# Hyena/mLSTM backbone on one core: filter units, first-norm modulation and late modulation rows are rescheduled

## The diff under test

TensorE now computes four modulation pairs (first norm's shift and scale, 16 tiles) instead of six; the first gate's 8 tiles join the rows on VectorE, which become 128. A norm's coefficients are split: `scales` (shift, scale) and `gates`, each with its own semaphore. In the prologue `taps(u + 1)` stands before `spectrum(u)`, the MLP's second layer is no longer behind a modulation half, each unit takes one modulation pair between its two spectra, the filter's sums are left in PSUM until the end, and SyncE issues all loads without waits, with filter inputs laid out per unit. The tokens' addition of positions moves from unit 2 to unit 1. In the down projections of the first two feed-forwards the four late tiles become eight, one after each block's step.

```diff
-ADA_PAIRS = 6
-ADA_FIRST = 24
+ADA_PAIRS = 4
+ADA_FIRST = 16
 ADA_TILES = 144 - ADA_FIRST
...
+        def rb_bank(n):
+
+            return 6 if n else 4
+
...
-            sp.dma_start(w3aug[0:FILT + 1, :], dram["w3aug"]).then_inc(s_w3, 16)
-            sp.dma_start(edecay[:], dram["log_decay"].to_broadcast([P, 4096])).then_inc(s_decay, 16)
+            def filter_unit(u):
+                sp.dma_start(w3aug[0:FILT + 1, u], dram["w3aug"][u]).then_inc(s_w3[u], 16)
+                sp.dma_start(edecay[:, u].rearrange("p d c -> p (d c)"),
+                             dram["log_decay"][u].to_broadcast([P, 1024])).then_inc(s_decay[u], 16)
+
+            filter_unit(0)
             sp.dma_start(dft_f[:], dram["dft_f"]).then_inc(s_fdft, 16)
             sp.dma_start(ones[:], dram["ones"]).then_inc(s_const, 16)
             sp.dma_start(ident[:], dram["ident"]).then_inc(s_const, 16)
-
-            sp.wait_ge(f_pe, PE_F["taps1"])
+            filter_unit(1)
             sp.dma_start(h[:], dram["tokens"]).then_inc(s_tok, 16)
-            sp.wait_ge(f_pe, PE_F["im1"])
             sp.dma_start(pos[:], dram["pos"]).then_inc(s_pos, 16)
-            sp.wait_ge(f_pe, PE_F["sums1"])
+            filter_unit(2)
+            filter_unit(3)
             load_w(0)
-            sp.wait_ge(f_pe, PE_F["im2"])
             load_w(1)
             load_pairs(2, 22)
             load_w(46)
...
                 if n == 0:
                     act.wait_ge(ada_mods, 2)
                 else:
-                    act.wait_ge(mods_ready, n)
+                    act.wait_ge(scales_ready, n)
                 for k in range(KT):
                     act.wait_ge(tn_ready, 8 * n + k + 1)
...
             def windows(u):
 
-                e0 = u // 2 * 2048 + u % 2 * 512
-                e = edecay[:, e0:e0 + 2048 - u % 2 * 512].rearrange("p (d c) -> p d c", c=1024)[:, :, 0:512] \
-                    if u % 2 == 0 else edecay[:, e0 - 512:e0 + 1536].rearrange("p (d c) -> p d c", c=1024)[:, :, 512:]
+                act.wait_ge(s_decay[u], 16)
+                e = edecay[:, u]
                 act.activation(e, e, ACT.Exp).then_inc(f_act, 1)
                 act.wait_ge(f_act, ACT_F[f"decay{u}"])
                 if u > 0:
...
                         last = act.activation(window[:, dr, t], e[:, dr], ACT.Exp, scale=col("neg_t", t))
                 last.then_inc(f_act, 1)
 
-            act.wait_ge(s_decay, 16)
             windows(0)
             for u in range(4):
                 o, c = u // 2, u % 2
...
                 act.activation(fsq[:], fk[:], ACT.Square).then_inc(f_act, 1)
                 if u < 3:
                     windows(u + 1)
+                if u == 3:
+                    squares(0, ALLC, range(4, KT))
                 act.wait_ge(f_pe, PE_F[f"re{u}"])
                 act.activation(kst[:, o, 0:2, c * 512:c * 512 + 512], ps[:, 6:8, :], ACT.Copy).then_inc(f_act, 1)
+                if u == 3:
+                    root(0, ALLC)
                 act.wait_ge(f_pe, PE_F[f"im{u}"])
                 act.activation(kst[:, o, 2:4, c * 512:c * 512 + 512], ps[:, 6:8, :], ACT.Copy).then_inc(f_act, 1)
-                act.wait_ge(f_pe, PE_F[f"sums{u}"])
-                act.activation(rnorm[:, o, c * 4:c * 4 + 4], ps[:, 0, 0:4], ACT.Copy).then_inc(f_act, 1)
                 if u == 2:
                     squares(0, ALLC, range(0, 4))
                     split_w(0)
-                if u == 3:
-                    squares(0, ALLC, range(4, KT))
-            act.wait_ge(f_act, ACT_F["sums3"])
-            act.activation(rnorm[:], rnorm[:], ACT.Sqrt, bias=col("eps_filt")).then_inc(f_act, 1)
+            act.wait_ge(f_pe, PE_F["sums3"])
+            act.activation(rnorm[:].rearrange("p o c -> p (o c)"), ps[:, 5, 16:32], ACT.Sqrt,
+                           bias=col("eps_filt")).then_inc(f_act, 1)
 
...
-            def ada_tile(c, i=0):
+            def ada_tile(c, i=0, per=4):
 
                 s = c % 2
-                dve.wait_ge(adaw_loaded[s], 16 * (c // 2 + 1) + 32 * i)
+                dve.wait_ge(adaw_loaded[s], 16 * (c // 2 + 1) + 8 * per * i)
                 if c > 0:
-                    dve.wait_ge(adaw_used, 2 * c - 1 + 8 * i)
+                    dve.wait_ge(adaw_used, 2 * c - 1 + 2 * per * i)
                 for cd in range(2):
                     dve.scalar_tensor_tensor(ada_w[:, s] if cd else ada_prod[:], ada_w[:, s], 1.0, cond_bc[:, cd],
                                              ALU.mult, ALU.mult,
-                                             accum_out=mod_cols[:, bass.ds(2 * (ADA_FIRST + c) + cd + 8 * i, 1)]
+                                             accum_out=mod_cols[:, bass.ds(2 * (ADA_FIRST + c) + cd + 2 * per * i, 1)]
                                              ).then_inc(adaw_used, 1)
 
-            def coefs(n):
+            def biased(t, n):
+
+                m = mods[:, t:t + n, :]
+                b = col("ada_b", t, n).rearrange("p (a b) -> p a b", b=1).to_broadcast([P, n, 2])
+                return dve.tensor_tensor(m, m, b, ALU.add)
+
+            def scales(n):
 
                 if n == 0:
                     dve.wait_ge(ada_mods, ADA_PAIRS)
                 else:
-                    dve.wait_ge(adaw_used, 48 * n)
-                    m = mods[:, 24 * n:24 * n + 24, :]
-                    b = col("ada_b", 24 * n, 24).rearrange("p (a b) -> p a b", b=1).to_broadcast([P, 24, 2])
-                    dve.tensor_tensor(m, m, b, ALU.add).then_inc(mods_ready, 1)
-                    dve.wait_ge(mods_ready, n)
+                    dve.wait_ge(adaw_used, 2 * (24 * n + 16 - ADA_FIRST))
+                    biased(24 * n, 16).then_inc(scales_ready, 1)
+                    dve.wait_ge(scales_ready, n)
                 g = col("norm_g", 8 * n, 8).rearrange("p (a b) -> p a b", b=1).to_broadcast([P, KT, 2])
                 dve.scalar_tensor_tensor(coef_a[:, n], mods[:, 24 * n + 8:24 * n + 16, :], 1.0, g,
-                                         ALU.add, ALU.mult).then_inc(coef_ready, 1)
+                                         ALU.add, ALU.mult).then_inc(coef_a_ready, 1)
+
+            def gates(n):
+
+                dve.wait_ge(adaw_used, 2 * (24 * n + 24 - ADA_FIRST))
+                biased(24 * n + 16, 8).then_inc(gates_ready, 1)
+                dve.wait_ge(gates_ready, n + 1)
                 dve.tensor_scalar(coef_g[:, n], mods[:, 24 * n + 16:24 * n + 24, :], 1.0 if n % 3 == 1 else 0.5,
-                                  None, ALU.mult).then_inc(coef_ready, 1)
+                                  None, ALU.mult).then_inc(coef_g_ready, 1)
 
             def norm(n, cols, final=False):
...
                 dve.wait_ge(rb_ready, n + 1)
+                rb = rb_bank(n)
                 if not final:
-                    dve.wait_ge(coef_ready, 2 * n + 2)
+                    dve.wait_ge(coef_a_ready, n + 1)
 
...
-                def rest(late=()):
-                    for c in late:
-                        ada_tile(c)
-                    if o < 5:
-                        coefs(o + 1)
+                def rest(c0=None):
                     loops = 0 if o == 4 else (nb - 3) // 2
                     if loops:
                         with dve.Fori(0, loops) as i:
                             step(0, i)
+                            if c0 is not None:
+                                ada_tile(c0, i, 2)
                             step(1, i)
+                            if c0 is not None:
+                                ada_tile(c0 + 1, i, 2)
                     for b in range(2 * loops, nb - 2):
                         step(b)
-                    dve.wait_ge(coef_ready, 2 * o + 2)
+                    if o < 5:
+                        scales(o + 1)
+                    if o != 1:
+                        gates(o)
+                    dve.wait_ge(coef_g_ready, o + 1)
                     for m in range(KT):
...
                 ffn_in(f, cols, first, c0, n_ada)
-                rest(range(c0 + 4 * NFI, c0 + 4 * NFI + 4) if n_ada == NFI else ())
+                rest(c0 + 4 * NFI if n_ada == NFI else None)
...
                 if u == 0:
                     ada_copy(0)
+                    ada_bias(0)
                 if u < 3:
-                    ada_bias(2 * u)
-                    ada_copy(2 * u + 1)
+                    ada_copy(u + 1)
                 dve.wait_ge(f_act, ACT_F[f"squares{u}"])
                 dve.tensor_tensor(fsq[:, 0], fsq[:, 0], fsq[:, 1], ALU.add).then_inc(f_dve, 1)
                 dve.wait_ge(f_dve, DVE_F[f"half{u}"])
+                if u < 3:
+                    ada_bias(u + 1)
                 dve.tensor_tensor(fsq[:, 0, 0], fsq[:, 0, 0], fsq[:, 0, 1], ALU.add).then_inc(f_dve, 1)
-                if u < 3:
-                    ada_bias(2 * u + 1)
-                if u == 2:
+                if u == 1:
                     dve.wait_ge(s_tok, 16)
                     dve.wait_ge(s_pos, 16)
                     for m in range(KT):
...
```

(109 more changed lines are left out.)

## What the kernel has to compute

```python
D_MODEL = 1024; SEQ = 256; CTX_LEN = 256; DEPTH = 2; D_FF = 2816
def ada_chunks(cond, w, b):                      # 9 x 1024 columns a layer
    return jnp.split(jax.nn.silu(cond) @ w + b, N_MOD, axis=-1)
def ada_pre(h, g, shift, scale):
    return rms_norm(h, g) * (1.0 + scale) + shift
def swiglu(u, w_in, w_out):
    gate, val = jnp.split(u @ w_in, 2, axis=-1)
    return (jax.nn.silu(gate) * val) @ w_out
# hyena_filters(...): a small two-layer MLP with sin, then
    h = h * window
    k = jnp.concatenate([fwd, jnp.zeros((HY_ORDER, 1, d), f32), bwd], axis=1)
    return k * lax.rsqrt(jnp.sum(k * k, axis=1, keepdims=True) + 1e-12)
# hyena_mixer(...):
    k_freq = jnp.fft.rfft(k, axis=1)
# reference(...), per layer l (the context rows likewise):
    h_lat = x + pos_embed_2d(n_lat, x.shape[-1], x.dtype)[None]
    m_lat = [m[:, None, :] for m in ada_chunks(c, ada_w[l], ada_b[l])]
    h_lat = h_lat + 0.5 * m_lat[2] * swiglu(ada_pre(h_lat, norm_g[l, 0], m_lat[0], m_lat[1]),
                                            ffn_w_in[l, 0], ffn_w_out[l, 0])
    u_lat = ada_pre(h_lat, norm_g[l, 1], m_lat[3], m_lat[4])     # the mixer, with gate m_lat[5]
    ...                                                          # second feed-forward: m_lat[6..8]
```

## Baseline

| what | before |
|---|---|
| timed runs, median (range) | 2142.89 us (2141.02 to 2143.49) |
| the profiled execution: its own time / its span | 2142.82 us / 2141.1 us |
| mean granted TensorE clock | 0.982 of full speed |
| TensorE (PE) busy | 2045.5 us, 96% |
| VectorE (DVE) busy | 1200.0 us, 56% |
| ScalarE (ACT) busy | 652.8 us, 30% |
| DMA over the span | 272.55 MB, mean 127 GB/s |
| the chain that ended last | PE 86%, DVE 7%, ACT 3%, DMA 2% |
| one modulation tile on VectorE (L723, two passes) | 120 tiles, 2 × 1219 ns |
| `w_lo` of one block (L701) | x172, mean 2291 ns |

### One profiled run, no edit

One profiled execution on the slowest core, in us unless ns is written; L12 is line 12 of the kernel. 1 busy time (PEld: TensorE's weight loads), 2 busy tenths in 40 slices (PEclk: granted clock), 3 DMA queues, 4 the chain that ended last, 5 costly groups with the idle time before them and its releaser, 6 DMA issues.

```text
span 2141.1 us, 25318 instructions
## 1 busy us (share of the span) xinstructions
PE 2045.5 (96%) x9780; PEld 1609.6 (75%) x9780; DVE 1200.0 (56%) x1606; ACT 652.8 (30%) x669; POOL 83.9 (4%) x153
## 2 busy tenths in 40 slices
PE   6789999999998999999989999999999999799999
PEld 2358888786885676888868688888866667398998
DVE  2566767537556757676753776423373235765445
ACT  2342222224222214222212422222244344444333
POOL 0000000000000000000000000000000000100000
PEclk9899999999999999999999999999999998899999
DMA  6625555422221012555542165322311213034553
GB/s 214 258 66 190 196 196 187 147 98 79 93 84 59 1 63 87 196 196 196 177 157 98 59 206 186 118 98 98 127 70 64 74 60 128 20 119 149 185 177 118
DMA packets 47079, 272.55 MB, mean 127 GB/s; under 512 B 5229, under 2 KB 5869, under 8 KB 22893
## 3 DMA queue, kind: packets, MB, share of 16 engines
q1 hardware_dynamic: 27870, 195.21, 25.7%
q0 software_dynamic: 19152, 76.55, 10.8%
HBM read 270.69 MB, written 1.05 MB: 127 GB/s over the span
## 4 chain that ended last, share of the span: by engine, by line
PE 86%; DVE 7%; ACT 3%; DMA 2%; issue 1%; DVEq 0%; ACTq 0%; POOLq 0%
PE ps L1243 24%; PE ps L1244 24%; PE ps L1245 24%; PE ps L1520 3%; PE ps L1530 2%; PE ps L1236 2%; DMA ada_raw<-ada_stream_dram 1%; DVE tn L778 1%; PE ps L1592 1%; DVE act_lo L764 1%; PE ps L1439 1%; PE ps L1675 1%; DVE w_lo L701 1%; PE ps L1578 1%; ACT w_hi L374 1%
## 5 line engine op out<-in xcount | busy, mean ns | idle before, releaser
L1243 PE MATMUL ps<-act_hi,w_hi 128*128 128x512 f32 (+1 forms) x2728 | 990.4, 363 | 31.7 <-DVE act_lo L831 16.0
L1244 PE MATMUL ps<-act_lo,w_hi 128*128 128x512 f32 (+1 forms) x2728 | 982.8, 360 | 0.0
L1245 PE MATMUL ps<-act_hi,w_lo 128*128 128x512 f32 (+1 forms) x2728 | 982.4, 360 | 0.0
L701 DVE TENSOR_TENSOR w_lo<-w_raw,w_hi 128x2048 fp32r<-128x2048 f32 x172 | 394.0, 2291 | 516.7 <-ACT w_hi L374 516.7
L1243 PEld LDWEIGHTS ps<-act_hi,w_hi 128*128 128x128 f32 x2728 | 518.8, 190 | 127.3 <-DVE act_lo L764 13.8
L1245 PEld LDWEIGHTS ps<-act_hi,w_lo 128*128 128x128 f32 x2728 | 518.8, 190 | 77.1
L1244 PEld LDWEIGHTS ps<-act_lo,w_hi 128*128 128x128 f32 x2728 | 519.1, 190 | 75.7 <-issue 1.0
L374 ACT ACTIVATE w_hi<-w_raw 128x2048 fp32r<-128x2048 f32 x172 | 329.0, 1913 | 643.6 <-PE ps L1245 643.6
L723 DVE SCALAR_TENSOR_TENSOR ada_prod<-ada_w,cond_bc 128x1024 f32<-128x1024 f32 x120 | 146.3, 1219 | 11.4 <-DMA ada_w<-ada_rows_dram 11.4
L723 DVE SCALAR_TENSOR_TENSOR ada_w<-ada_w,cond_bc 128x1024 f32<-128x1024 f32 x120 | 146.3, 1219 | 0.0
L417 ACT ACTIVATE silu_g<-ps 128x1024 f32<-128x1024 f32 (+1 forms) x44 | 40.5, 920 | 307.3 <-PE ps L1245 307.3
(11 more groups left out here) (198 smaller groups left out, 1163.1 us busy)
## 6 DMA issues: line engine op xcount, KB each, us to landing
w_raw<-w_stream_dram SPq DMA_DIRECT2D x172, 1024.0 KB, 4.8
ada_w<-ada_rows_dram POOLq DMA_DIRECT2D x120, 512.0 KB, 3.8
ada_raw<-ada_stream_dram POOLq DMA_DIRECT2D x12, 1024.0 KB, 7.2
bd<-bd_dram SPq DMA_DIRECT2D x4, 768.0 KB, 6.2
edecay<-log_decay_dram SPq DMA_DIRECT2D x1, 2048.0 KB, 20.7
h<-tokens_dram SPq DMA_DIRECT2D x1, 2048.0 KB, 8.7
wg<-wg_dram SPq DMA_DIRECT2D x3, 512.0 KB, 4.8
w3aug<-w3aug_dram SPq DMA_DIRECT2D x1, 1040.0 KB
```

What stands on the lines that cost most here:

```text
L701: dve.tensor_tensor(w_lo[:, g % 2, :], w_raw[:, g % 2, :], w_hi[:, g % 2, :].bitcast(F32), ALU.subtract).then_inc(w_lo_done, 1)
L1243: pe.matmul(out, wh, xh, start=start, stop=False)
L1244: pe.matmul(out, wh, xl, start=False, stop=False)
L1245: return pe.matmul(out, wl, xh, start=False, stop=stop)
```

## A guess before measuring

The prediction took TensorE's waits in the prologue and at the start of two down projections as what the change touches. It summed 2143 − 23 − 17 = 2103 us, 8 times in 10 between 2088 and 2117.

## Measured

Faster: a run takes 1.2% less time than it did.

| what | before | after |
|---|---|---|
| timed runs, median (range) | 2142.16 us (2141.02 to 2143.49) | 2116.25 us (2113.75 to 2118.29) |
| ratio to before, 95% interval | | 0.9876 [0.9864, 0.9888] |
| the profiled execution: its own time / its span | 2142.82 / 2141.1 us | 2115.98 / 2114.3 us |
| mean granted TensorE clock | 0.982 | 0.979 |
| VectorE busy | 1200.0 us | 1217.2 us |

The kernel became 26 us faster; 40 were forecast. The clearest way to split the gain is to read when the first norm's row matmul (`rms_rows`), and that of every later norm, starts in each trace.

A forecast was written before the change was run, and what follows sets the result against it.

The forecast's parts named there:

- down projections of the first two feed-forwards: Start of two down projections: with the late modulation tiles spread, both TensorE waits (5.3 and 7.5 us) go, gaining 17 us.
- The prologue, predicted 23 us: Prologue: net gain of 23 us, the first norm tile starting near 103 us instead of 125.9 us.
- The second MLP layer no longer behind a load: 9 us: Prologue: the second MLP product waits only for its sine, no longer for the first modulation load, worth 9 us.
- Loads: 12 of 15 us back, 3 us kept: Prologue: two later modulation loads hold the chain 6.7 and 8.3 us; 12 us come back, 3 stay through shared bandwidth.
- Unit boundaries: 3 us given back: Prologue: VectorE holds the next unit's taps behind the modulation pair's bias, a loss of some 3 us.
- Two dropped pairs: 5 us: Prologue: two dropped modulation pairs, their turns and the warming matmuls beside them give about 5 us.
- The chain from unit 2 to unit 3: Prologue: squares, a weight split, taps, then slow spectrum matmuls, 5.8 us, stay as before.
- The strongest way to slower: Down projections: each of 16 spread tiles finds its load late and holds the next block, giving about 2150 us; slower 0.02.

## Afterwards

### Why the prediction was right in direction and forecast 40 us where 26 came

**The main cause, shown.** The larger part of the gain, 16 of 26 us, comes from the down projections of the first two feed-forwards. Before, four modulation tiles of 2.4 us each on VectorE, with their waits for loads, stood ahead of the third block's operands, and TensorE waited 5.3 and 7.5 us and then ran its next nine to eleven matmuls at half clock. With only this part of the change put into the kernel before, it took 2126.8 us against 2142.8, 16.0 us less, and TensorE was busy 46.7 of 46.7 us in the stretch where it had been busy 41.4. The prediction said 17 us; between the norms of the changed kernel's trace it is 17.2. The eight added tiles cost nothing that shows, as forecast: the two feed-forwards took 372.4 and 372.7 us with eight tiles spread in each, and 372.5 and 372.4 with four.

**The prologue, predicted 23 us, measured 10.5.** This is the step that failed, and not by its size alone: up to unit 3's first spectrum, where all its terms lie, only 2.6 us were won, and the rest came from a part that the sum did not have. Three marks in the traces, in us:

| start of | before | changed | with filler in the waits |
|---|---|---|---|
| unit 0's first spectrum | 32.7 | 28.5 | 28.5 |
| unit 3's first spectrum | 105.5 | 102.9 | 92.0 |
| the first norm's row matmul | 124.7 | 114.2 | 103.0 |

The parts of the forecast, each against the traces:

- *The second MLP layer no longer behind a load: 9 us.* Unit 0's taps start at 16.5 us instead of 23.8: 7.3 us. The sine was ready at 9.9 us, but sixteen filler matmuls stood ahead of the second layer until 12.4. At unit 0's first spectrum 4.3 us are left, since unit 1's taps now stand ahead of it.
- *Loads: 12 of 15 us back, 3 us kept.* This term was too large from the start. The 15 us were the time of two loads in the chain of waits; TensorE ran other matmuls, filler among them, during most of it and waited only 3.7 us for loads behind unit 0's first spectrum in the kernel before. After the change it waits 1.1 + 4.1 us at the second pair, whose last load is on the chain for 15.9 us. With tokens, later filter units and weights held until that pair had landed, the pair caused no wait at all, so the shared bandwidth was the reason, as the prediction said; it was larger than the 3 us given. Holding them moved the wait to unit 2's own weights (4.3 us), so the kernel took 2113.8 us, 2.5 less with overlapping ranges.
- *Unit boundaries: 3 us given back.* They were 0.9 + 1.5 and 0.9 + 4.1 us, 7.5 together; the positions' addition (68.3 to 71.0 us on VectorE), which the change moved ahead of the windowing of unit 2's taps, is part of the last. Moving the bias behind the next unit's taps on VectorE brought the kernel from 2116.3 to 2109.5 us, and about 4 us of this can be followed in the trace from that place on.
- *Two dropped pairs: 5 us.* Not measured by itself. From unit 0's first spectrum to unit 3's, where this term, the loads and the boundaries were to give 14 us together, the kernel took 72.8 us before and 74.5 after, so 1.7 us more.
- *The clock: left out.* The sum reckoned all matmuls of the units before unit 3 at full pace. The change had dropped the filler matmuls between the units, and the granted clock read 0.50 to 0.66 in several stretches between 34 and 106 us. The taps of units 2 and 3 took 7.2 us each where 3.7 is full pace. With filler in those same waits the clock read 1.00 throughout, the way from unit 0's first spectrum to unit 3's took 63.5 us instead of 74.5, and the kernel took 2108.1 us instead of 2116.3. This is the largest term that was missing: 10.9 of the 20.4 us by which the units fell short of 23. The other 9.5 lie in the loads, the boundaries, the dropped pairs and the second layer; they were not separated further.
- *The chain from unit 2 to unit 3 (squares, a weight split, the windowing of unit 3's taps) "stays".* It did: TensorE waited 9.0 us ahead of unit 3's first spectrum, and 7.2 before. But the tail behind it, for which the prediction had no term, won 7.9 us (11.3 instead of 19.2 us from unit 3's first spectrum to the row matmul), because squares, root and square sums now run beside the spectra. With the tail alone in its old order the kernel took 2126.0 us instead of 2116.3.

So two errors offset each other in part: the reordered units gave 2.6 us, far less than 23, and the tail gave 7.9 us that the sum had no term for. That is luck: the measured 2116.3 us lies just inside the stated range of 2088 to 2117 us (one of its four runs took 2118.3), and with the tail's old order the kernel lay outside. With filler the units give 13.5 us and the tail 8.2, so that the first norm tile starts at 104.2 us; that this is near the forecast 103 is a coincidence of the same two errors.

The Trainium skill, "TensorE: Matmul & The Clock Gate", section "Why this matters for your kernels", advises against idle gaps between bursts of matmuls, since the clock drops behind them. The trace agrees: behind the wait of 4.1 us the next matmuls ran at 0.50, and with the gaps filled they did not. On the loads, "DMA: Bandwidth & Descriptors", section "Queues, rings and completion order" of the Trainium skill, says that a DMA engine takes turns between the queues that have work. The traces fit: between 15 and 60 us a 1 MB modulation load took 5.9 us (median) in the kernel before and 10.7 us in the changed one, where SyncE's queue moved 7.2 MB beside it instead of 3.3.

**The strongest way to slower** did not occur: none of the spread tiles held a block, and TensorE's waits for `act_lo` in that stage are gone.

What stays open: how much of the prologue would be won by filler, bias and load order together was not tried, and what the dropped fifth and sixth modulation pairs gave was not measured by itself. The filler won 11.2 us up to the first norm in its trace and 8.1 us of the kernel's time; in that trace the mLSTM sublayer took 3.6 us longer, and whether it does so in every run is not known.

### What to carry to other kernels

Work that an off-path engine has slack for should be spread over the slack block by block: four tiles at the head of each of two stages cost 16 us together, and the same tiles and four more cost nothing that shows between the blocks. The time of a load in the chain of waits is not what its engine waits for it: here 15 us stood in the chain for 3.7 us of waiting. When filler matmuls are dropped and waits remain, price the next matmuls at both clock levels, since what is lost behind a wait can exceed the wait (3.5 us in unit 2's taps behind 0.9 + 1.5 us of waiting). And when all loads are issued at once, ask which one is needed first: with the tokens ahead of them in the queue and held back, unit 2's own weights kept TensorE waiting for 4.3 us.

### What the runs showed of the hardware that was not expected

The clock fell also where TensorE hardly waited. With the bias moved, these are stretches of 2 us (columns as above) around the timeline shown for that kernel:

```profile
38.00:40.00 2.00, 2.00 (x7) 0.86 (x4) 1.60 (x2) 0.00 (x0) 0.53 (x1) 0.55 0.98 311
40.00:42.00 2.00, 2.00 (x6) 0.93 (x5) 1.97 (x4) 0.00 (x0) 0.00 (x0) 1.00 0.99 403
42.00:44.00 2.00, 1.67 (x12) 1.22 (x10) 1.86 (x5) 1.02 (x1) 0.00 (x0) 1.00 1.02 418
44.00:46.00 2.00, 2.00 (x11) 1.40 (x12) 2.00 (x2) 1.02 (x1) 0.00 (x0) 1.00 0.94 389
46.00:48.00 2.00, 2.00 (x4) 0.77 (x3) 0.04 (x1) 1.97 (x3) 0.00 (x0) 0.66 0.82 344
48.00:50.00 2.00, 2.00 (x4) 0.81 (x3) 0.00 (x0) 2.00 (x4) 0.00 (x0) 0.50 0.37 156
```

Between 42.6 and 44.7 us TensorE ran only matmuls of two and one columns, with 0.33 us of waiting, after a load wait of 4.4 us that had ended at 36.4; the clock was back at 1.00 by 40 us and at 0.50 again from 48 us, in the midst of the taps. In the kernel before, one such group (one column wide, at 93.3 us) with 0.39 us of waiting left the taps behind it at full pace (3.70 us). Whether the narrow matmuls or the earlier wait did it was not separated.

Second, the granted clock and the durations disagree at the very start. In the kernel before TensorE sat idle for 7.9 us until the eight matmuls at 17.4 us, and the granted clock of the stretch from 10 to 20 us reads 1.00, yet they took 1.93 us, where eight of the same shape took 1.06 us at 50.5 us. The rows' durations are the better witness there.
